# A depthwise convolution stage laid out by channel and phase, with resident taps and a LayerNorm beside the projections

### What is the reference?

```python
proj = jnp.einsum('bsd,de->bse', h, w_in[l])
q, k, v, glu, gates = jnp.split(proj, SPLIT_POINTS, axis=-1)
q = apply_rope(q.reshape(B, S, N_HEADS, 2, HEAD_DIM), cos, sin)
k = apply_rope(k.reshape(B, S, N_HEADS, 2, HEAD_DIM), cos, sin)
...
att = chunk_causal_diff_attention(q, k, v, lam)        # 8 heads
...
glu = glu + b_glu[l]
ga, gb = jnp.split(glu, 2, axis=-1)
u = ga * jax.nn.sigmoid(gb)
u = causal_depthwise_conv(u, dw_kernel[l], dw_bias[l])  # 31 taps, 1024 channels
u = jax.nn.silu(layer_norm(u, conv_ln_g[l], conv_ln_b[l]))
conv = jnp.einsum('bsc,cd->bsd', u, w_pw2[l]) + b_pw2[l]

g = jax.nn.sigmoid(gates + b_gate[l])
g_att, g_conv = jnp.split(g, 2, axis=-1)
mixed = jnp.einsum('bsd,de->bse', g_att * att + g_conv * conv, w_out[l])
h = layer_norm(DEEPNORM_ALPHA * h + mixed, ln1_g[l], ln1_b[l])
ff = jnp.square(jax.nn.relu(jnp.einsum('bsd,df->bsf', h, w_ff1[l])))
ff = jnp.einsum('bsf,fd->bsd', ff, w_ff2[l])
h = layer_norm(DEEPNORM_ALPHA * h + ff, ln2_g[l], ln2_b[l])
```

### What was edited?

The partition of the shuffled layout becomes (channel, phase) in place of (phase, channel), so that one DMA transfer does what 8 did on the way in and 16 on the way out for two chunks. The steps run over four chunks of the first half, the same four of the second, and then the other four chunks of both; four Wm tiles stay in SBUF, and wd is gone. The glu weights have four buffers, xh is loaded four times, and the convolution comes two steps after its glu. The raw convolution output is shuffled back before LayerNorm; the mean and 1/deviation are spread over the partitions by matmuls of three bf16 parts each. Centering, scaling and silu work in the natural channel layout and are interleaved with the projections of the first head; all 32 pointwise groups follow these projections. The load of xn is cut in four and comes later; buffers are moved to make room.

```diff
+def step(u):
+    return u // 4 % 2, 4 * (u // 8) + u % 4
+def group_cut(k, e):
+    return k.cq[e // 4 % 2][:, 4 * (e % 4):4 * (e % 4) + 4, :]
+def by_block(half, tl):
+    return half.rearrange("p (q j n) -> p j q n", q=8, n=16)[:, 4 * tl:4 * tl + 4]
...
-    def taps_out(c):
-        sp.wait_ge(s["s_wm"], c + 1)
-        sp.dma_start(out=k.wd[c], in_=k.Wm[c % 2][:, :, :, :].rearrange("p g m n -> p (g m n)")).then_inc(s["d_wd"], 16)
-    def taps_in(u):
-        sp.wait_ge(s["s_conv"], 2 * (u - 1))
-        sp.wait_ge(s["d_wd"], 16 * KC)
-        sp.dma_start(out=k.Wm[u % 2][:, :, :, :].rearrange("p g m n -> p (g m n)"),
-                     in_=k.wd[u - KC]).then_inc(s["d_wm%d" % (u % 2)], 16)
     def spread(u):
-        hf, c = u // KC, u % KC
+        hf, c = step(u)
         sp.wait_ge(s["s_us"], u + 1)
-        sp.dma_start(out=k.ud[hf, c * 128:(c + 1) * 128, :],
-                     in_=k.ust[u % 2][:, :, :, :].rearrange("p q j n -> p (q j n)")).then_inc(s["d_ud%d" % (u % 2)], 16)
+        rows = k.ud[hf, c * 128:(c + 1) * 128, :]
+        sp.dma_start(out=rows, in_=k.ust[u % 2][:, :, :, :].rearrange("p q j n -> p (q j n)")
+                     ).then_inc(s["d_ud%d" % (u % 2)], 16)
         sp.wait_ge(s["d_ud%d" % (u % 2)], 16 * (u // 2 + 1))
         if u >= 3:
             sp.wait_ge(s["s_conv"], 2 * (u - 2))
-        rows = k.ud[hf, c * 128:(c + 1) * 128, :].rearrange("(g c) (q f) -> q c g f", c=16, q=8)
-        for q in range(8):
-            sp.dma_start(out=k.U2[u % 3][16 * q:16 * q + 16, :, :], in_=rows[q]).then_inc(s["d_u2%d" % (u % 3)], 16)
-    def gather(hf, part):
-        sp.wait_ge(s["s_z"], 16 * hf + 4 * part + 4)
-        rows = k.zd[hf, part * 256:(part + 1) * 256, :].rearrange("(c2 g c) (p f) -> p c c2 g f", c2=2, c=16, p=8)
-        for p in range(8):
-            for c2 in range(2):
-                sp.dma_start(out=rows[p][:, c2], in_=k.cm[16 * p:16 * p + 16, 2 * part + c2, hf * 1024:(hf + 1) * 1024]
-                             .rearrange("p (g f) -> p g f", f=128)).then_inc(s["d_zd"], 16)
-        sp.wait_ge(s["d_zd"], 256 * (4 * hf + part + 1))
-        if hf and part == 0:
-            sp.wait_ge(s["s_pw2"], 16)
-        sp.dma_start(out=k.zT[:, 2 * part:2 * part + 2, :],
-                     in_=k.zd[hf, part * 256:(part + 1) * 256, :].rearrange("(c p) f -> p c f", p=128)
-                     ).then_inc(s["d_zT"], 16)
+        sp.dma_start(out=k.U2[u % 3][:, :, :], in_=rows.rearrange("(g c) (q f) -> (c q) g f", c=16, q=8)
+                     ).then_inc(s["d_u2%d" % (u % 3)], 16)
+    def gather(m):
+        hf, c = step(2 * m)
+        rows = k.zd[hf, c * 128:(c + 2) * 128, :]
+        sp.wait_ge(s["s_y"], 4 * (m + 1))
+        sp.dma_start(out=rows.rearrange("(g c) (p f) -> (c p) g f", c=16, p=8), in_=k.cq[m % 2][:, :, :]
+                     ).then_inc(s["d_zd"], 16)
+        sp.wait_ge(s["d_zd"], 16 * (m + 1))
+        if hf:
+            sp.wait_ge(s["s_wm"], c + 2)
+        sp.dma_start(out=k.cm[:, c:c + 2, hf * 1024:(hf + 1) * 1024],
+                     in_=rows.rearrange("(c p) f -> p c f", p=128)).then_inc(s["d_cr"], 16)
     for u in range(2 * KC):
-        if u < KC:
-            taps_out(u)
-        else:
-            taps_in(u)
         spread(u)
-        if u >= 11 and u < 15:
-            gather(0, u - 11)
-    for part in range(4):
-        gather(1, part)
+        if u >= 4 and u % 2 == 0:
+            gather(u // 2 - 2)
+    gather(6)
+    gather(7)
...
-    for c in range(2, KC):
-        load_wgl(k, c)
+    load_wgl(k, 2)
+    load_wgl(k, 3)
     load_xt(k, 2)
     load_xt(k, 3)
-    for tg in range(4):
-        po.dma_start(out=k.xn_bf[:, :, tg * 512:(tg + 1) * 512],
-                     in_=k.xnT[:, tg * 512:(tg + 1) * 512].rearrange("(k p) n -> p k n", p=128)).then_inc(s["d_xn"], 16)
...
     def center(n):
-        hf = n // 16
-        cut = group_cut(k, hf, n % 16).rearrange("p (g t) -> p g t", t=128)
-        po.wait_ge(s["s_norm"], hf + 1)
-        if n >= 2:
-            po.wait_ge(s["s_z"], n - 1)
-        po.tensor_tensor(out=k.t1[n % 2][:, :, :], in0=cut, in1=k.mean[hf][:, :].unsqueeze(1).to_broadcast([128, 4, 128]),
+        tg, c = n // KC, n % KC
+        po.wait_ge(s["d_cr"], 16 * (8 if tg // 2 else 6))
+        po.wait_ge(s["s_bc"], 2 * (tg // 2) + 1)
+        if n >= NT:
+            po.wait_ge(s["s_z"], n - NT + 1)
+        po.tensor_tensor(out=in_blocks(k.t1[n % NT][:, :]), in0=raw_cut(k, n), in1=by_block(k.bmean[:, :], tg % 2),
                          op=ALU.subtract).then_inc(s["s_t0"], 1)
+    def load_xn(tg):
+        if tg == 0:
+            po.wait_ge(s["s_glu"], 42)
+        if tg == 1:
+            po.wait_ge(s["s_glu"], 48)
+        if tg == 2:
+            po.wait_ge(s["s_u"], 48)
+        if tg == 3:
+            po.wait_ge(s["d_ud0"], 128)
+            po.wait_ge(s["d_ud1"], 128)
+            po.wait_ge(s["s_stat"], 32)
+        po.dma_start(out=k.xn[tg][:, :, :], in_=k.xnT[:, tg * 512:(tg + 1) * 512].rearrange("(k p) n -> p k n", p=128)
+                     ).then_inc(s["d_xn%d" % tg], 16)
     for u in range(2 * KC):
-        if u == KC - 1:
+        if u == 4:
+            po.wait_ge(s["s_glu"], 12)
+            load_xh(k, 1)
+        if 4 <= u < KC:
+            load_wgl(k, u)
+        if u == 8:
             po.wait_ge(s["s_glu"], 24)
+            load_xh(k, 0)
+        if u == 12:
+            po.wait_ge(s["s_glu"], 36)
             load_xh(k, 1)
-        if u >= 11 and u < 15:
-            for n in range(4 * (u - 11), 4 * (u - 11) + 4):
-                center(n)
-        squares(2 * u)
-        squares(2 * u + 1)
-        if u == 2 * KC - 1:
-            po.wait_ge(s["s_glu"], 48)
-            for hf in range(2):
-                po.dma_start(out=k.wpw[:, :, hf * 512:(hf + 1) * 512],
-                             in_=k.w_pw2[:, hf * 512:(hf + 1) * 512].rearrange("(k p) n -> p k n", p=128)
-                             ).then_inc(s["d_wpw"], 16)
+        if u >= 2:
+            squares(2 * u - 4)
+            squares(2 * u - 3)
+        if u == 12:
+            load_wqkv(k, 0)
+            load_wqkv(k, 1)
+        if u == 14:
+            load_xn(0)
+    load_xn(1)
+    for e in range(28, 32):
+        squares(e)
     po.wait_ge(s["s_conv"], 32)
-    load_wqkv(k, 0)
-    load_wqkv(k, 1)
-    load_wg(k, 0)
+    po.dma_start(out=k.wpw[:, :, :], in_=k.w_pw2[:, :].rearrange("(k p) n -> p k n", p=128)).then_inc(s["d_wpw"], 16)
     po.memset(k.VX[0][:, :, 128:129], 1.0).then_inc(s["s_ones"], 1)
-    for n in range(16, 32):
-        center(n)
+    load_xn(2)
+    load_xn(3)
...
-    for u in units[:NB]:
-        rope(u)
+    for i in range(16):
+        center(i)
+        rope(units[2 * i])
+        rope(units[2 * i + 1])
+    for n in range(16, 32):
+        center(n)
...
     def conv(u):
-        if u < KC:
-            pe.wait_ge(s["s_wm"], u + 1)
-        else:
-            pe.wait_ge(s["d_wm%d" % (u % 2)], 16 * ((u - KC) // 2 + 1))
-        pe.wait_ge(s["d_u2%d" % (u % 3)], 128 * (u // 3 + 1))
+        hf, c = step(u)
+        pe.wait_ge(s["s_wm"], c + 1)
+        pe.wait_ge(s["d_u2%d" % (u % 3)], 16 * (u // 3 + 1))
         for b in range(2):
             if u >= 1:
                 pe.wait_ge(s["s_y"], 2 * u - 1 + b)
                 rows = k.U2[u % 3][:, 4 * b + gi, :].rearrange("p (j n) -> p j n", n=20)
                 out = P8[:, 4 + b, gi * 128:(gi + 1) * 128].rearrange("p (j n) -> p j n", n=16)
                 for m in range(5):
-                    mm = pe.matmul(out, k.Wm[u % 2][:, 4 * b + gi, m, :], rows[:, :, 4 - m:20 - m], start=(m == 0),
+                    mm = pe.matmul(out, k.Wm[c % 4][:, 4 * b + gi, m, :], rows[:, :, 4 - m:20 - m], start=(m == 0),
                                    stop=(m == 4))
...
+    def spread(hf):
+        if hf == 0:
+            pe.wait_ge(s["s_u"], 48)
+        for i in range(2):
+            pe.wait_ge(s["s_parts"], 2 * hf + i + 1)
+            if hf:
+                pe.wait_ge(s["s_bc"], i + 1)
+            for q in range(8):
+                for part in range(3):
+                    mm = pe.matmul(P8[:, 2 * i + q // 4, q % 4 * 128:q % 4 * 128 + 128],
+                                   k.first[:, q:q + 1].to_broadcast([128, 128]), k.parts[i][:, part, :],
+                                   start=(q % 4 == 0 and part == 0), stop=False, skip_group_check=True)
+            mm.then_inc(s["s_spread"], 1)
+    def pw2(o):
+        tg, dc = o // KC, o % KC
         if o == 0:
-            pe.wait_ge(s["d_wpw"], 32)
-        if i == 0:
-            pe.wait_ge(s["d_zT"], 64 * (hf + 1))
+            pe.wait_ge(s["d_wpw"], 16)
+            pe.wait_ge(s["s_bc"], 4)
+        if dc == 0:
+            pe.wait_ge(s["s_z"], 8 * (tg + 1))
         if o >= 4:
             pe.wait_ge(s["s_cm2"], o - 3)
         for c in range(KC):
-            rhs = k.zT[:, c, :].rearrange("p (q j n) -> p j q n", q=8, n=16)[:, 4 * tl:4 * tl + 4]
```

(258 more changed lines are left out.)

99 lines of the change are left out of this document (36 added, 63 removed), and 3 rows, old and new, of the table r.

### What did one profiled run look like?

How to read it: one execution, slowest core, us unless ns; L and a number is a source line. 1 busy time by engine, 2 the same in 40 slices (tenths; PEclk the granted TensorE clock), 3 DMA queues, 4 the chain that set the end, 5 groups by cost and what they waited for, 6 DMA issues and landing times.

```text
span 1940.2 us, 42617 instructions; the slowest of 8 cores (1924.3 to 1940.2 us)
## 1 busy us (share of the span) xinstructions
PE 1649.7 (85%) x15488; PEld 1038.5 (54%) x15488; DVE 923.5 (48%) x2445; ACT 861.3 (44%) x1047; POOL 452.3 (23%) x960
## 2 busy tenths in 40 slices
PE   2478964439898998989999898998959999999998
PEld 1255533215577676767667676765624444444443
DVE  1475322203545555565554656554354447175344
ACT  0021243421467676766667676667823122041120
POOL 3022221413333334343333433331100000000000
PEclk9789977779999999999999999999979999999999
DMA  9965444631424224252333402018144555655552
GB/s 145 200 152 160 136 125 124 99 67 26 55 40 67 54 40 78 40 91 40 52 57 62 78 18 32 18 19 174 21 136 155 173 173 162 186 199 145 170 180 83
DMA packets 161275, 195.74 MB, mean 101 GB/s; under 512 B 124080, under 2 KB 137904, under 8 KB 150192
## 3 DMA queue, kind: packets, MB, share of 16 engines
q1 hardware_dynamic: 137536, 130.39, 25.1%
q0 software_dynamic: 23536, 62.63, 17.3%
HBM read 189.54 MB, written 45.09 MB: 121 GB/s over the span
## 4 chain that ended last, share of the span: by engine, by line
PE 68%; DVE 10%; issue 7%; DMA 6%; ACT 5%; SPq 2%; POOL 2%; DVEq 0%; ACTq 0%; POOLq 0%
PE P L729 12%; PE P L836 11%; PE P L867 10%; PE P L772 10%; PE P L753 7%; PE P L733 6%; PE P L649 4%; ACT PT L955 2%; PE P L697 2%; PE P L795 2%; PE P L666 2%; DMA ud<-ust 2%; ACT cm L917 2%; PE P L856 1%; SPq L361 1%
## 5 line engine op out<-in xcount | busy, mean ns | idle before, releaser
L955 ACT ACTIVATE PT<-P,cst 128x1024 bf16<-128x1024 f32 (+1 forms) x576 | 581.8, 1063 | 258.1 <-PE P L753 255.6
L772 PE MATMUL P<-VX,PT 128*128 128x129 bf16 x4352 | 318.2, 223 | 52.9 <-DVE PT L1189 47.1
L772 PEld LDWEIGHTS P<-VX,PT 128*128 128x128 bf16 x4352 | 284.3, 99 | 92.8 <-issue 64.0
L1179 DVE CAST VX<-P 128x128 bf16<-128x128 f32 x256 | 74.5, 291 | 355.5 <-PE P L729 354.6
L753 PE MATMUL P<-KQ 64*128 64x128 bf16 x4352 | 190.1, 219 | 18.1 <-ACT PT L955 13.3
L729 PE MATMUL P<-wqkv,xo_bf 128*128 128x384 bf16 x1024 | 202.1, 334 | 0.0
L549 POOL TENSOR_TENSOR kq<-ra,rb 128x64 bf16<-128x64 f32 (+1 forms) x256 | 107.2, 419 | 349.3 <-DVE rb L1183 349.2
L753 PEld LDWEIGHTS P<-KQ 64*128 64x128 bf16 x4352 | 131.0, 94 | 59.9 <-issue 26.1
L836 PE MATMUL P<-h1T,W 128*128 128x512 bf16 x608 | 134.2, 382 | 16.2 <-DMA h1T<-h1b 16.2
L729 PE MATMUL P<-wqkv,xn_bf 128*128 128x256 bf16 x1024 | 144.3, 277 | 0.0
L649 PE MATMUL P<-xo_bf,wgl 128*128 128x512 bf16 x512 | 116.7, 387 | 29.4 <-DMA xo_bf<-xoT 29.4
(11 more groups left out here) (119 smaller groups left out, 2096.0 us busy)
## 6 DMA issues: line engine op xcount, KB each, us to landing
W<-wfb SPq DMA_DIRECT2D x39, 1024.0 KB, 5.7
Wb<-wfb SPq DMA_DIRECT2D x25, 1024.0 KB, 5.7
wfb<-w_ff POOLq DMA_DIRECT2D x16, 1024.0 KB, 8.5
wd<-Wm SPq DMA_DIRECT2D x8, 1280.0 KB, 5.1
Wm<-wd SPq DMA_DIRECT2D x8, 1280.0 KB, 7.0
xo<-xown POOLq DMA_DIRECT2D x16, 512.0 KB, 4.6
y<-h POOLq DMA_DIRECT2D x16, 512.0 KB, 3.3
wqkv<-w_qkv POOLq DMA_DIRECT2D x8, 768.0 KB, 9.2
```

The lines of the kernel that those rows point to most:

```text
L772: mm = pe.matmul(P8[:, 4 + b.jj % 2, c * 129:(c + 1) * 129], pt[:, c, i * 128:(i + 1) * 128], k.VX[b.h % 2][:, sl, 0:129], start=(b.first ...
L955: ac.activation(out=k.PT[b.n % NP][:, :, 0:n], in_=P8[:, 2 * b.buf:2 * b.buf + 2, 0:n], func=AF.Exp, bias=cst[:, 0:1], scale=0.125).then_i ...
L1179: ve.tensor_copy(out=k.VX[h % 2][:, tb, 0:128], in_=pps[:, 256:384])
```

### What were the times without the change?

| What | Value |
|---|---|
| median of three runs | 1944.34 us |
| profiled execution, its own time | 1941.26 us |
| its span, on its slowest core | 1940.2 us |
| TensorE matmul, busy | 1649.7 us (85%) |
| VectorE, ScalarE, GpSimd, busy | 923.5, 861.3, 452.3 us |
| TensorE busy, 0 to 90 us of the span, by 30 us | 0.64, 21.70, 12.73 us |
| TensorE busy, 330 to 450 us, by 30 us | 6.47, 19.29, 14.57, 11.20 us |
| stores of Wm (wd), from issue to landing | 8 of 1280 KB, 5.1 us |
| loads of Wm (wd), from issue to landing | 8 of 1280 KB, 7.0 us |

### Faster or slower?

Run time went down by 5.0%.

The kernel after takes 0.9502 of the time of the kernel before (95% interval 0.9468 to 0.9536), from a median of 1941.8 us: about 97 us less, or 1845 us. Its profiled execution took 1846.6 us, and its slowest core spans 1845.6 us in place of 1940.2 us. The plain median of its four runs, 1861.2 us, is not used: in two of them the cores of one die show a lower granted clock in the records, and the ratio leaves those runs out.

The account below looks back on a forecast made before the run. It took a serial chain across engines and DMA queues to bound the kernel before attention; its terms ran 85, 265, 290, 338 to 396 us at attention, some 106 us earlier, giving 1838 us (1806 to 1870 us).

Parts of the forecast that it names:

- a serial chain over engines and queues: Up to the first attention batch, about 502 us: engines and DMA queues wait on each other in series, TensorE often idle.
- the rest of the kernel would pass the gain on unchanged: Behind the attention start: no work changes, so the gain of some 106 us should reach the end.
- the waits for U2 (41.7 us) and zT (30.2 us): Stall before attention in the kernel before: 41.7 us for first U2 tiles and 30.2 us for zT, called the largest.
- Start, predicted to end step 2 near 85 us: First glu steps: VectorE builds two tap chunks from about 38 us, two more between steps; step 2 ends near 85 us.
- Thirteen steps of 12.5 us, 15 us for xh, 3 us for taps: Remaining convolution steps after step 2: with xh loads and later taps, they bring the time to 265 us.
- Last convolution and statistics, 14 us: After the thirteen steps: the last convolution, its shuffle and its statistics add 14 us.
- Norm of the second half, 11 us: After the last statistics: the second half's norm adds 11 us, reaching 290 us.
- Projection pairs, "with friction 3.0 us a pair", 48 us: After the norm: VectorE paces 16 pairs with a 0.86 us scale and two ropes, 48 us, reaching 338 us.
- Pointwise groups, 56 us: After the projections: 32 groups at 1.74 us take 56 us, so attention starts at about 396 us.
- The risk of large transfers with small pieces, 7 us more in every step: Shuffles in 16 steps: late U2 gives back the whole 106 us, kernel 1950 us; chance of slower 0.02.

### Why was the prediction right in sum and wrong in several of its steps?

The prediction was 1838 us (1806 to 1870 us), a gain of 106 us, all of it ahead of the attention. Measured were 97 us, and in the trace 94.8 us of lead at the first exponential and 94.6 us at the end. So it was right that a serial chain over engines and queues bound this stretch, and that the rest of the kernel would pass the gain on unchanged.

The main cause: the chain of the 16 convolution steps lost what held it, in two places. From step 11 to the last statistics the kernel gains 38 us: LayerNorm and silu of the first half had stood between steps 11 and 14 and made them 23.9 us each in place of 12.5 us, some 46 us in all. With this work alone moved behind the steps the old kernel won 17 us of the 46 us and lost the rest behind them. Up to step 4 it gains another 38 us: the first convolution no longer waits 19.5 us for its input, and the rope tables no longer stand in the path. The last 18 us come between the statistics and the attention. How the work goes through DRAM decides what is left of all this: with the new kernel's shuffle transfers cut into 8 and 16 pieces again and nothing else changed, it loses 44 us of its 97 us.

What the prediction read wrong in the kernel before: it called the waits for U2 (41.7 us) and zT (30.2 us) the largest, but TensorE's wait for ust, 54.2 us, is larger, and 38.2 us of it are the four long steps. Nor are the 41.7 us all of the first U2 tiles: 13.5 us are the wait for the last one, at 341.0 us. The sum took the gain of the four steps all the same, by counting every step at 12.5 us, but the prediction never named what had made them long.

- **Start, predicted to end step 2 near 85 us.** It ended at 72.8 us. The prediction saw the crowded queues and named the loads of xn and the traffic of Wm. It missed that the rope tables, 16 us of VectorE and ScalarE behind step 2, lay on the path as well. With xn and Wm cleared alone the old kernel took 1.002 of its time; with the tables, the later glu weights and the second half's tokens moved too, 0.990, and step 3 started at 74.6 us in place of 104.4 us.
- **Thirteen steps of 12.5 us, 15 us for xh, 3 us for taps.** Steps 3 to 15 took 166.8 us (74.9 to 241.7 us), against 180.5 us predicted. Undisturbed steps take 11.9 us, and the three waits for xh sum to 8.4 us, not 15 us.
- **Last convolution and statistics, 14 us.** They took 30.3 us (241.7 us to the last statistics at 272.0 us). The last store to ud took 9.5 us and U2 4.0 us, beside the loads of xn that the change puts there: the crowding moved from the start to the end. TensorE waited 12.5 us for this U2.
- **Norm of the second half, 11 us.** 8.6 us, to the first paced projection at 280.6 us.
- **Projection pairs, "with friction 3.0 us a pair", 48 us.** This is the step that failed most: 4.38 us a pair, 68 us from the first paced one (280.6 us) to the pointwise groups (348.9 us). No engine was that busy: VectorE 2.2 us a pair (the prediction had put it at 2.9 us), GpSimd 2.6 us, TensorE 3.0 us, from their shares of 290 to 325 us. The prediction took the engines as running beside each other. But GpSimd's center followed its own ropes, VectorE's scale and ropes followed the center, and GpSimd's ropes followed these. With the center one group ahead and nothing else changed a pair took 2.95 us and the kernel 0.939 of the time before, 22 us less than the kernel after.
- **Pointwise groups, 56 us.** 58 us.
- **The risk of large transfers with small pieces, 7 us more in every step.** It pointed the wrong way. The merged U2 does take 3.9 us to land and not 2.1 us, but undisturbed steps stayed at 11.9 us. The prediction gave the merging no term of its own, and it saves SyncE 0.44 us of issue for each of 8 or 16 pieces, in an engine that also has to wait for every landing in between.

The misses in the start and the steps (some 24 us early) and those behind them (some 36 us late) cancel in good part, so that the sum came within 9 us. That is luck, and no sign that the steps were sized well.

### What carries over to other kernels?

Before work is interleaved, follow it once round the engines: if an engine's next piece waits for its own last piece by way of another engine, the pair costs the sum of the ring and not the largest busy time (4.38 us against 3.0 us here), and issuing one group ahead cuts it (2.95 us). Two delays that overlap hide each other, so clearing one can show nothing (1.002 of the time, against 0.990 for both); look at what ends last once it is gone. Count the issues of an engine that carries a chain of dependent transfers, since 0.44 us for each can set the pace of every step, and issue the last short transfer of a chain before the bulk loads.

### What was not expected of the hardware?

- A 512 KB store to zd landed in 5.0 us as a median of the kernel after. With the convolution one step behind its glu the last one went out beside 4 MB of loads and took 29.3 us. The 320 KB store to ud ranged from 2.1 us to 9.5 us in the kernel after.
- Issuing stretches with the queues' load: with the transfers in pieces, 8 transfers of 40 KB took 4.8 us to issue near 210 us, where 8 times 0.44 us would be 3.5 us, and single issues went to 2.7 us beside the last loads.
- After its long waits TensorE shows a lower granted clock for a while: the first convolution of the kernel before, behind 19.5 us of idleness, took 4.4 us at a granted clock of 0.50 (the level of 1.2 GHz), where the same 40 matmuls took 2.34 us at 1.00 (2.4 GHz) in undisturbed steps. The mean granted clock of the profiled core rose from 0.944 to 0.966 with the gaps gone.
- A rope product of GpSimd that starts while VectorE scales took 718 ns in place of 319 ns: the instruction is the same, and with the center one group ahead the two engines run at the same time.
